# Three output tiles, one probability tile, other homes for weights, and moved cache copies in a hybrid decoder layer

**Trace summary.** How to read it: one execution, slowest core, us unless ns; L and a number is a source line. 1 busy time by engine, 2 the same in 40 slices (tenths; PEclk the granted TensorE clock), 3 DMA queues, 4 the chain that set the end, 5 groups by cost and what they waited for, 6 DMA issues and landing times.

```text
span 1476.7 us, 22346 instructions; the slowest of 8 cores (1438.7 to 1476.7 us)
## 1 busy us (share of the span) xinstructions
PE 1161.9 (79%) x7192; PEld 579.6 (39%) x7192; DVE 718.8 (49%) x1245; ACT 454.1 (31%) x912; POOL 264.2 (18%) x236
## 2 busy tenths in 40 slices
PE   3865978766468666578677857879999999999994
PEld 1443436334233333233334423434444444444441
DVE  1412553542254545333243336885364463554887
ACT  0132334322423232222213313673413314223442
POOL 3422320320111313200000001341000000000334
PEclk9887999887698888789899888999999999999997
DMA  9965223267796643799998567628668558663112
GB/s 183 171 149 116 51 77 99 84 160 153 156 160 170 160 118 83 131 162 170 161 181 146 106 108 206 188 84 112 190 99 198 161 96 225 127 133 86 58 80 106
DMA packets 57699, 199.48 MB, mean 135 GB/s; under 512 B 6162, under 2 KB 18578, under 8 KB 51316
## 3 DMA queue, kind: packets, MB, share of 16 engines
q0 software_dynamic: 16768, 70.82, 32.6%
q1 hardware_dynamic: 40820, 127.24, 30.1%
HBM read 249.12 MB, written 106.89 MB: 241 GB/s over the span
## 4 chain that ended last, share of the span: by engine, by line
PE 54%; DMA 24%; DVE 8%; issue 6%; ACT 6%; POOL 2%; DVEq 0%; SPq 0%; ACTq 0%; POOLq 0%
PE ps L862 15%; PE ps L848 15%; PE ps L584 13%; DMA arena<-kv 7%; DMA osc<-arena 4%; DMA arena<-xmt 3%; DMA arena<-osc 3%; DMA arena<-xm 3%; PE ps L618 3%; PE ps L828 2%; ACT arena L949 2%; DMA v2048p<-arena 2%; PE ps L733 1%; DVE arena L1192 1%; ACT arena L1043 1%
## 5 line engine op out<-in xcount | busy, mean ns | idle before, releaser
L584 PE MATMUL ps<-arena 128*128 128x512 bf16 (+2 forms) x1760 | 369.1, 368 | 99.8 <-DMA arena<-xmt 32.1
L584 PEld LDWEIGHTS ps<-arena 128*128 128x128 bf16 x1760 | 164.0, 105 | 290.3 <-issue 162.0
L848 PE MATMUL ps<-arena 128*128 128x512 bf16 (+1 forms) x1280 | 242.5, 349 | 1.3 <-ACT arena L1071 1.1
L862 PE MATMUL ps<-arena 128*128 128x512 bf16 x1088 | 240.3, 381 | 3.8 <-DVE arena L1380 2.9
L1392 DVE TENSOR_TENSOR arena<-ps,arena 128x512 f32<-128x512 f32 x238 | 162.6, 691 | 36.5 <-DVE arena L1392 27.8
L848 PEld LDWEIGHTS ps<-arena 128*128 128x128 bf16 x1280 | 115.0, 98 | 122.9 <-issue 3.5
L1081 ACT ACTIVATE arena<-ps 128x512 f32<-128x512 f32 (+1 forms) x160 | 82.2, 529 | 250.3 <-PE ps L848 250.3
L862 PEld LDWEIGHTS ps<-arena 128*128 128x128 bf16 x1088 | 106.3, 98 | 131.5 <-issue 6.8
L1380 DVE TENSOR_TENSOR arena<-arena 128x512 bf16<-128x512 f32 (+1 forms) x80 | 52.1, 651 | 152.8 <-ACT arena L1081 152.8
L949 ACT ACTIVATE arena<-ps,arena 128x256 bf16<-128x256 f32 x192 | 75.2, 475 | 150.1 <-DVE arena L1198 148.7
L1294 DVE TENSOR_TENSOR arena<-ps,arena 128x512 f32<-128x512 f32 x64 | 44.0, 691 | 139.0 <-ACT arena L1018 131.3
(11 more groups left out here) (134 smaller groups left out, 1095.8 us busy)
## 6 DMA issues: line engine op xcount, KB each, us to landing
kv2048s<-c SPq DMA_DIRECT2D x64, 1020.0 KB, 8.5
arena<-kv POOLq DMA_DIRECT2D x24, 1024.0 KB, 24.8
kv512s<-c SPq DMA_DIRECT2D x16, 1008.0 KB, 12.3
arena<-xm SPq DMA_DIRECT2D x17, 512.0 KB, 4.8
y<-arena SPq DMA_DIRECT2D x17, 512.0 KB, 2.6
arena<-wup POOLq DMA_DIRECT2D x8, 1024.0 KB, 18.5
arena<-wdn POOLq DMA_DIRECT2D x8, 1024.0 KB, 10.8
osc<-arena SPq DMA_DIRECT2D x16, 264.0 KB, 2.4
```

The costliest lines, as they stand in the source:

```text
L584: m = pe.matmul(ps[B.bank(key)][:, 0:n], w[:, kc, :], xsrc[:, kc, tok], start=(kc == 0), stop=(kc == KC - 1))
L848: m = pe.matmul(ps[B.bank(x)][:, 0:n], wup_t[G % 2][:, kc, fi * 128:(fi + 1) * 128], x1B[bi][:, kc, :], start=(kc == 0), stop=(kc == KC - 1))
L862: m = pe.matmul(ps[B.bank(key)][:, :], hid[G % 2][bi][:, fi, tt % 4 * 128:tt % 4 * 128 + 128], wdn_t[G % 2][:, fi, hf * 512:(hf + 1) * 512 ...
```

**Starting point.**

| | value |
|---|---|
| median of 3 runs | 1478.45 us (1475.17 to 1481.2) |
| profiled execution | 1477.82 us, span of its slowest core 1476.7 us |
| spans of the cores | 1438.7 to 1476.7 us |
| busy: PE / DVE / ACT / POOL | 1161.9 / 718.8 / 454.1 / 264.2 us |

**Reference program.**

```python
z = x @ w_in                        # conv B|C|h, q,k,v of three head groups, two gates
yc = B * causal_depthwise_conv3(C * h)
for window, dil in ((128, 1), (512, 4), (2048, 16)):
    q, k = rope(q), rope(k)
    # prompt: every query sees itself and 128 positions at distances dil, 2*dil, ...
    # sample: the same over cache_kv plus the 8 new positions
    p, lse = masked_softmax_lse(q @ k.T * 64**-0.5, valid)
    o_g = p @ v
ya = sum_g softmax_g(lse_g) * o_g
m  = sigmoid(gc) * (yc @ w_conv_out) + sigmoid(ga) * (ya @ w_attn_out)
x1 = LN(ALPHA * x + m @ w_o)
x2 = LN(ALPHA * x1 + relu(x1 @ w_up)**2 @ w_down)
# outputs: x2, the last conv rows, and the shifted key/value caches (copied from the input caches)
```

**Change tried.**

- OS has three tiles in place of two, and they now lie in Sm, the score buffer of the samples. The staging of value outputs has three tiles too. The probabilities of the prompt units have one tile in place of two, and those of the samples get tiles of their own (Ps, PTs).
- The conv weights wcv, the conv state buffers and O3 get memory that is free sooner: the conv weights are loaded after PV 7, and unit 16 no longer waits for the end of all projections. The convolution input is held in two blocks of 514 columns in place of one whole row.
- The first gate weights are loaded after the third conv group, Wo after the second last step but one of the samples, the first up and down weights after their last.
- In list L: PT u-1 stands ahead of S u, and other steps between PT and PV; units 16 on have PT, S and read-back first; the gates' own projections (g3, g4) come ahead of the products g1, g2; in the samples, "stp" and the first "sv" are steps apart. The samples are spread by cost over the gates.
- Cache copies: 31 in place of 46 at attention units, 4 in place of 8 at the gates, none in place of 7 in the last group pairs; four sevenths in place of a third of the steps "u" with G from 1 to 5.

```diff
-        Pb = [ar.alloc(BF16, 2, 4, 256)]
+        Sf = Sm.rearrange("p a b -> p (a b)")
+        OS = [Sf[:, 528 * i:528 * i + 528].rearrange("p (j c) -> p j c", j=2) for i in range(3)]
+        Pb = ar.alloc(BF16, 2, 4, 256)
...
-        OS = [ar.alloc(F32, 2, 264) for _ in range(2)]
         ar.free(kT[2], qT[2], Vx[2])
         alloc_group(0)
-        ar.free(kT[1], qT[1], Vx[1], tabm, *wr, *rt, *ok, *vst, xq, tpr[1], *OS)
+        wcv_t = [ar.alloc(BF16, 3, KC, 128) for _ in range(2)]
+        us = ar.alloc(F32, NSEQ, 10)
+        ust = ar.alloc(F32, 32)
+        cst = ar.alloc(F32, 512)
+        O3 = [ar.alloc(F32, 3, 2, 264) for _ in range(2)]
+        ar.free(kT[1], qT[1], Vx[1], tabm, *wr, *rt, *ok, *vst, xq, tpr[1])
...
-                groups += [[("S", u)], [("PT", u - 1)] if u else [], [("PV", u - 1)] if u else []]
+                groups += [([("PT", u - 1)] if u else []) + [("S", u)], [("PV", u - 1)] if u else []]
...
-        L += [("PT", 15), ("PV", 15)]
+        L += [("PT", 15), ("S", 16), ("RB", 0), ("PV", 15)]
...
-            groups += [[("S", u), ("RB", v)], [("PT", u - 1)] if v else [], ([("PV", u - 1)] if v else []) + ([("MG", v - 1)] if v >= 1 else []), [("YT", v - 2)] if v >= 2 else []]
+            groups += [[("PT", u - 1), ("S", u), ("RB", v)], [], [("PV", u - 1)] + ([("MG", v - 1)] if v >= 1 else []), [("YT", v - 2)] if v >= 2 else []]
...
-            sam += [[("stp", bt), ("sv", bt, 0)], [("sv", bt, 1)], [("sv", bt, 2)], [("sv", bt, 3), ("so", bt)]]
+            sam += [[("sk", bt, q)] for q in range(3)] + [[("sk", bt, 3), ("se", bt)], [("stp", bt)]]
+            sam += [[("sv", bt, q)] for q in range(3)] + [[("sv", bt, 3), ("so", bt)]]
...
         def act_exp(u):
-            P = Pb[u % 2]
-            if u >= 2:
-                act.wait_ge(S["mm"], B.end(("PT", u - 2, 1)))
+            P = Pb
+            if u >= 1:
+                act.wait_ge(S["mm"], B.end(("PT", u - 1, 1)))
...
         def dve_max(u):
-            if u < 16 and u >= 2:
-                dve.wait_ge(S["d_os%d" % (u % 2)], 16 * (u // 2))
-            elif u == 16:
-                projections_over(dve)
+            if u < 16 and u >= 3:
+                dve.wait_ge(S["d_os%d" % (u % 3)], 16 * (u // 3))
...
+                elif x == ("PV", 7):
+                    pool.wait_ge(S["mm"], B.end(("PV", 7, 1)))
+                    for i in range(2):
+                        pool_wcv(i)
...
+                elif x[0] == "c" and x[2] == 4 and x[1] < 3:
+                    pool.wait_ge(S["mm"], B.end(("cB", x[1], 4)))
+                    if x[1] < 2:
+                        pool_wcv(x[1] + 2)
+                    else:
+                        pool_wg(0)
...
-                elif x == ("sy", 3):
-                    pool.wait_ge(S["yae"], 16)
-                    pool.wait_ge(S["d_cstp"], 16)
-                    pool.wait_ge(S["d_csts"], 16)
-                    pool.dma_start(out=Wo, in_=wo.rearrange("p (k c) -> p k c", k=KC)).then_inc(S["d_wo"], 16)
-                    pool_up(0)
-                    pool_dn(0)
+                    elif KVN[x] == 29:
+                        pool.dma_start(out=Wo, in_=wo.rearrange("p (k c) -> p k c", k=KC)).then_inc(S["d_wo"], 16)
+                    elif KVN[x] == 31:
+                        pool_up(0)
+                        pool_dn(0)
...
-                    if x[2] in (1, 4) and x[1] < 4 and NCG:
+                    if x[2] == 2 and x[1] % 2 == 0:
                         copy_at(B.end(("g3", x[1], x[2])))
...
-                if x[0] in ("S", "PT") and x[1] < 24 and x[1] >= 1:
+                if x[0] == "S" and 1 <= x[1] < 16 or x[0] == "PT" and (x[1] < 16 and x[1] % 4 or x[1] >= 16 and x[1] % 2):
                     copy_at(B.end(x + ((1, 3) if x[0] == "S" else (1,))))
...
-                    if UPN[x] % 3 == 1:
+                    if x[1] < 6 and UPN[x] * 4 % 7 < 4:
                         copy_at(B.end(x) - 1)
```

More of the change, by code:

```diff
@@ L221, in build_program @@
         ok = [ar.alloc(F32, 2, 512) for _ in range(2)]
-        vst = [ar.alloc(F32, 256) for _ in range(2)]
+        vst = [ar.alloc(F32, 256) for _ in range(3)]
         ar.free(kT[1], qT[1], Vx[1])
@@ L244, in build_program @@
         kvr = [ar.alloc(BF16, 4096) for _ in range(4)]
-        wcv_t = [ar.alloc(BF16, 3, KC, 128) for _ in range(2)]
-        O3 = [ar.alloc(F32, 3, 2, 264) for _ in range(2)]
         yb = [ar.alloc(BF16, 2, 256) for _ in range(2)]
[L248 to L252, removed]
+        ux = [ar.alloc(F32, 514) for _ in range(2)]
+        Ps = ar.alloc(BF16, 2048)
+        PTs = ar.alloc(BF16, 2, 8, 128)
+        tmpd = ar.alloc(F32, 4, 64)
+        usum = ar.alloc(F32, 64)
+        yas = ar.alloc(F32, 64)
+        ar.free(wcv_t[0])
+        wg_t = [ar.alloc(BF16, 2, KC, 128)]
+        ar.free(kT[0], qT[0], Vx[0], Pb, PTt)
         Wc = ar.alloc(BF16, 4, D)
         Wa = ar.alloc(BF16, 2, D)
-        wg_t = [ar.alloc(BF16, 2, KC, 128) for _ in range(2)]
-        ar.free(uext, us, ust, cst, *wcv_t, *O3, *yb, Pb[1])
+        wg_t.append(ar.alloc(BF16, 2, KC, 128))
+        ar.free(*ux, us, ust, cst, wcv_t[1], *O3, *yb)
         mixB = [ar.alloc(BF16, 8, n) for t0, n in BLOCKS]
@@ L259, in build_program @@
         sga = ar.alloc(F32, 2, 512)
[L260 to L263, removed]
+        lns = [ar.alloc(F32, 16) for _ in range(4)]
         hid = [[mixB[bi][:, 4 * par:4 * par + 4, :] for bi in range(NB)] for par in range(2)]
-        ar.free(*kvr, Sm, Pb[0], PTt, Qbd, smk, maskd, *qTs, *kTs, *Vs, tmpd, usum, yas)
+        ar.free(kvr[0], kvr[1])
         Wo = ar.alloc(BF16, KC, D)
+        ar.free(kvr[2], kvr[3])
         wup_t, wdn_t = [ar.alloc(BF16, KC, 512)], [ar.alloc(BF16, 4, D)]
+        ar.free(Sm, Ps, PTs, Qbd, smk, maskd, *qTs, *kTs, *Vs, tmpd, usum, yas)
         lnt = ar.alloc(F32, 2, D)
-        lns = [ar.alloc(F32, 16) for _ in range(4)]
         xf = [ar.alloc(F32, D) for _ in range(3)]
@@ L273, in build_program @@
         ar.free(xT, xpl2, yaT, ycT, masks)
-        x1b = [ar.alloc(BF16, D) for _ in range(2)]
-        rl = [ar.alloc(F32, 512) for _ in range(2)]
+        x1b = [ar.alloc(BF16, D, tight=True) for _ in range(2)]
+        rl = [ar.alloc(F32, 512, tight=True) for _ in range(2)]
         x1B = [ar.alloc(BF16, KC, n) for t0, n in BLOCKS]
@@ L308, in build_program @@
             L += [("qk", 2, bi, 0), ("qk", 2, bi, 1)]
[L309 to L313, removed]
+        L += [("v", 2, idx) for idx in range(5)]
+        for b in range(4):
+            L += [("kp", 2, b)]
+            for r in range(4):
+                L += [("vp", 2, 4 * b + r)] + ([("v", 2, 5 + 3 * b + r)] if r < 3 else [])
         for g in (1, 0):
@@ L328, in build_program @@
                 L.insert(at, ("one", 0))
-        L += [("PT", 15), ("PV", 15)]
+        L += [("PT", 15), ("S", 16), ("RB", 0), ("PV", 15)]
         groups = []
-        for u in range(16, 24):
+        for u in range(17, 24):
             v = u - 16
-            groups += [[("S", u), ("RB", v)], [("PT", u - 1)] if v else [], ([("PV", u - 1)] if v else []) + ([("MG", v - 1)] if v >= 1 else []), [("YT", v - 2)] if v >= 2 else []]
-        groups += [[("PT", 23)], [("PV", 23), ("MG", 7), ("YT", 6)]]
+            groups += [[("PT", u - 1), ("S", u), ("RB", v)], [], [("PV", u - 1)] + ([("MG", v - 1)] if v >= 1 else []), [("YT", v - 2)] if v >= 2 else []]
@@ L335, in build_program @@
+        groups += [[("PT", 23)], [("PV", 23), ("MG", 7), ("YT", 6)], [], []]
         fill = []
         for i in range(4):
-            fill += [("c0", i)] + ([("ct", i - 1)] if i > 0 else []) + [("c", i, bi) for bi in range(NB)]
+            fill += ([("ct", i - 1)] if i > 0 else []) + [("c0", i)] + [("c", i, bi) for bi in range(NB)]
         P4AT = len(L)
-        L += spread(groups, fill, lambda x: COST[x[0]])
-        L += [("ct", 3)]
-        P5AT = len(L)
+        rest = spread(groups, fill, lambda x: COST[x[0]]) + [("ct", 3)]
@@ L342, in build_program @@
+        for f in range(8):
+            for bi in range(5):
+                rest.append(("g", f, bi))
+                if f == 0 and bi == 1:
+                    rest.append(("YT", 7))
         sam = []
         for bt in range(4):
-            sam += [[("sk", bt, q)] for q in range(3)] + [[("sk", bt, 3), ("se", bt)]]
-            sam += [[("stp", bt), ("sv", bt, 0)], [("sv", bt, 1)], [("sv", bt, 2)], [("sv", bt, 3), ("so", bt)]]
-        gates = [("g", f, bi) for f in range(8) for bi in range(5)]
@@ L347, in build_program @@
-        at, sy = 0, None
-        for n, x in enumerate(gates):
+            sam += [[("sk", bt, q)] for q in range(3)] + [[("sk", bt, 3), ("se", bt)], [("stp", bt)]]
+            sam += [[("sv", bt, q)] for q in range(3)] + [[("sv", bt, 3), ("so", bt)]]
+        COST.update(S=2.2, PT=1.8, PV=1.0, YT=0.4, MG=0, RB=0, g=4.7)
+        total = sum(COST[x[0]] for x in rest)
+        done, at, sy = 0.0, 0, None
+        for x in rest:
             L.append(x)
-            if n == 1:
```

(32 more changed lines are left out.)

71 lines of the change are left out of this document (33 added, 38 removed), and 2 rows, old and new, of the table S.

**Outcome.** Faster: a run takes 6.4% less time than it did.

The changed kernel took 1382.95 us (median of 4 runs, 1381.83 to 1383.81) beside 1476.81 us for the kernel before; the ratio is 0.9364, with a 95% interval of 0.9333 to 0.9395.

What follows compares the result with a forecast made beforehand. TensorE was taken to set the time, never idle from about 1,020 us on. Savings of 52, 30, 25 and 15 us sum to 122; less 27 given back, 95 us off gives 1,383 us, range 1,335 to 1,430.

Steps and rivals of the forecast that it cites:

- All gain must come from the idle time before the up and down projections: Whole kernel: TensorE is never idle from about 1,020 us on, so gains must come from idle time in the 900 us before.
- 52 us for three late weight loads: TensorE's waits for first conv weights (19.1 us), attention output weights (14.9) and Wo (18.2): all 52 us come off.
- 30 us for the samples' exp and copy: Samples, ahead of the first value product: waits for ScalarE's exp (18.2 us) and VectorE's copy (11.7) filled, 30 us off.
- 25 us for the third output tile, and little cost of one probability tile: Units 1 to 15: more time per store takes 25 of 37 us off TensorE's bank waits; one probability tile costs little.
- 15 us in the conv stage: Conv stage, 420 to 600 us, TensorE idle 62.6 us: the wider gap between PT and PV saves about 15 us.
- 27 us given back to keys and values: Stretch from 660 to 780 us, DMA engines full: TensorE arrives sooner, waits more for samples' keys and values, 27 us back.
- 19 more copies under the projections as the way to a slower kernel: Up and down projections: copies fill DMA, delaying weights or last y stores; near 1,495 us; slower by over 0.5%: chance 0.03.

**Why the prediction of 1,383 us was right, and which steps under it were not.**

The changed kernel took 1382.95 us. The prediction looked for the gain in the right stretch and named most of its sources, but that its total is right to a microsecond is luck, in two places. It gave the move of the copies no effect in its sum, and the move had two of about 60 us that cancel. And its terms come to 95 us, beside 92 measured without that move, although one was some 35 us too large, a gain of 24 us was not in it, and the amount given back was too large. The main cause of the measured 94 us is the new memory plan with the new order of steps: with the cache copies put back at their old steps the kernel still took 1382.41 us, 92 us less than before. The move of the copies (31 in place of 46 at the attention units, 54 in place of 35 under the up and down projections) adds nothing to the total, as it takes 64 us off the stretch up to the first down projection (919.3 to 855.4 us) and puts 61.5 us on the rest (465.0 to 526.5 us).

- **All gain must come from the idle time before the up and down projections.** True of the gain, but not of the loss. Behind the point from which TensorE had hardly been idle (3.8 us from 1,020 us to its last product at 1,458), the change made one stop of 58.2 us.
- **52 us for three late weight loads.** The waits for the first conv weights, the attention output weights and Wo did shrink, from 19.1, 14.9 and 18.2 us to none, 7.0 and none. But with the load times of the first and the last put back (and of the first gate, up and down weights), in the new memory places, the kernel was only 12.7 us slower. This term was mis-sized: TensorE waited 16.7 us for the conv weights again, and the first conv transpose came only 5.0 us later. A wait was taken as a gain without asking what else ended just then. The wait for the attention output weights came back, with 13.2 us, only in the run with the old order of gates and samples.
- **30 us for the samples' exp and copy.** The two waits fell from 18.2 and 11.7 us to 5.9 and none. With the old order in gates and samples the wait for the copy was 16.3 us again and the kernel 15.7 us slower, to which the 6.2 us more of waiting for the attention output weights belong too. The exp part was put down to the wrong thing, as in the same run its wait stayed at 6.8 us.
- **25 us for the third output tile, and little cost of one probability tile.** Right in size: with two tiles the changed kernel took 22.6 us more. But the tile works only with the rest of the change. In the kernel before, on top of the new order, it gave nothing that could be told (0.9837 against 0.9835, each with an interval of 0.005 to either side): conv weights and unit 16 there wait for the last store anyhow, and TensorE's wait for these weights grew from 18.1 to 25.9 us. And the prediction gave the order of transposes (of the probabilities of one unit) ahead of the scores of the next no gain of its own; alone in the kernel before it gave 23.7 us. What the single probability tile costs was not measured.
- **15 us in the conv stage.** From first to last conv transpose the time fell from 147.9 to 131.9 us, by 16.0. It is not the twelve copies that left this stage, as with all copies back it took 132.7 us; that the wider gap between the transposes and the values products did it was not isolated.
- **27 us given back to keys and values.** This step failed. Those waits were 17.7 us before and 17.9 after. The stage got less DMA work, not more, as four copies had left it and twelve the conv stage ahead of it. With the copies at their old steps the waits were 30.1 us: the effect is real, but 12.4 us and not 27, and the moved copies hid it.
- **19 more copies under the projections as the way to a slower kernel.** It was priced as a rival with a chance of 0.03, and its mechanism came true. Where the DMA share had been 0.71 it was 0.97; the 1 MB copies landed 50.7 us after issue in place of 8.5; the first store of y left at 1,271.5 us, some 50 us after it was ready, and landed 30.5 us later. In the kernel before, with only the copies moved, the time was 1,495.75 us; the prediction had said 1,495 for that end. That the two agree is partly luck, as 1,495 supposed the earlier waits unchanged, and there too the stretch ahead of the first down projection became shorter (by 38.1 us in the profiled execution, with 44.5 us lost behind it). In the changed kernel the gain ahead is larger than the loss.

With y issued by GpSimd and nothing else changed, the kernel took 1336.62 us. So the stop was mostly a matter of y standing behind the copies in SyncE's program and queue: the stores took 15.0 us (median) beside the copies, and the end lost 10 us in place of 61. The Trainium skill, page "DMA: Bandwidth & Descriptors", section "Issuing engines are not separate DMA queues", says that issuing from several engines at once saves only the sequencer's time to start a transfer, which it calls usually small beside the transfer. Here that time was not small: SyncE's median issue of a copy took 5.6 us, the 54 copies ahead of y kept it busy for 386 us, and the other engine saved 46.3 us; the measurement decides. The same page's "Queues, rings and completion order" says that a DMA engine takes turns between the queues that have work for it; the trace agrees: in the run with y on GpSimd's queue a store of y landed 15.0 us after its issue, while a copy on SyncE's queue took 50.1 us (medians).

What stays open: the order of transposes and scores (23.7 us, alone in the kernel before), the third tile (22.6), the gates' and samples' order (15.7) and the load times (12.7) add up to 74.7 of the 92 us, but not all were measured in the same kernel, and such parts need not add up. The other 17 or so, among them the earlier start of unit 16, the third tile for staging value outputs, the convolution input in two blocks and the weaker wait for the samples' exp, were not isolated. The old order of transposes and scores was not tried in the changed kernel, whose single probability tile is bound to the new one.

**What to carry to other kernels.**

Work moved off a crowded stretch has to be paid where it lands: count its rate against what the stretch can take (here 7.5 us a copy with the DMA engines full, so 54 copies want 405 us, and from the first copy at 885 us to the first finished y at 1,222 us there are 337), and do not leave it in the same queue ahead of stores on which buffers depend. A wait row is not what its removal gives: two waits of 25.0 us for weights came back at a cost of 12.7. And a buffer added ahead of a wait for everything may give nothing until that wait is gone too; the third tile gave 22.6 us without such a wait behind it, and none that could be told with it.

**What the runs showed of the hardware.**

The issue of a DMA is not always short. SyncE's issue instructions of the 1 MB copies, as count, duration in ns (min/median/max) and first and last start, first in the kernel before:

```profile
L1587 SPq DMA_DIRECT2D kv2048s<-c x64: 571/572/1886, 423.4 to 1340.3; - x64
...
DMA to landing us min/median/max: 5.3/8.5/31.3
```

and in the changed kernel:

```profile
L1598 SPq DMA_DIRECT2D kv2048s<-c x64: 571/5623/15146, 587.1 to 1264.7; - x64
...
DMA to landing us min/median/max: 6.3/50.7/62.4
```

With one copy in 7.5 us and 50.7 us from issue to landing, some 6.8 copies are under way at once. This fits a queue that takes a copy only when an earlier one has drained, which no run isolates. What the timeline shows is that the issuing engine ran at the pace of the transfers and that everything behind in its program was late as well. During such a stop TensorE also loses clock: it was granted 1.00 of full speed (2.4 GHz) while busy without a gap, and a mean of 0.57, near the lower level of 1.2 GHz, between 1,240 and 1,304 us, of which it was busy for 5.88 us. Last, the DMA engines moved 165 GB/s under the copies from 900 to 960 us, with a share of 0.97, and this did not slow TensorE: 60.00 us busy and 304 products in 60 us, against 60.00 us and 303 before the change (1,080 to 1,140 us, share 0.71).
